# Retention layers of a hybrid decoder step: projection by feature in three fp32r passes, rotation by feature, sample products at four groups of rows

## The chip, the cores and the metric

One core of one Trainium2 chip runs the whole program. The metric is the device time of one execution in microseconds. Engines are named as in the profile: PE is TensorE (PEld its weight loads), DVE VectorE, ACT ScalarE, POOL GpSimd, SP the engine that issues most transfers.

## The reference

One inference step of four layers, for a prompt of 512 tokens and for 8 samples of one token each: retention, sparse attention, gated delta rule, retention. The change concerns the retention layers 0 and 3. Their mixer, cut to what matters:

```python
def retention_mixer(h, w_in, gn, w_out, S0, q0):          # h: (B, T, 1024), w_in: (1024, 6144)
    z = h @ w_in                                          # q, k: 8 heads x 128; v, gate: 8 heads x 256
    q, k, v, gate = ...
    q = rotary(q, pos)
    k = rotary(k, pos) * (R_DK ** -0.5)
    o, S = retention_chunked(q, k, v, log_gamma, S0)      # chunks of 128 tokens
    o = group_norm_heads(o, gn)
    return (o * jax.nn.silu(gate)) @ w_out, S

# per head and chunk
att = (qi @ ki.T) * dec
o = att @ vi + (qi * exp(g)) @ S
S = S * exp(gl) + (ki * exp(gl - g)).T @ vi
```

For a sample the chunk is one token: its state of 128 x 256 is decayed, the outer product of its k and v is added, and its q is multiplied with the new state. Outputs are the tokens' results and all states.

## The kernel before

The program is written out stage by stage, with semaphores by hand; each engine's order is its code's. A layer is: the former layer's output projection, `norm_and_transpose` (the normed tokens turned so that features lie on partitions, `hT`), and the mixer. Layer 2 keeps `hT` as two fp32r tensors, `h_high` and `h_low`, rounded value and remainder, and multiplies them with weights split in the same way, in three passes (low weight by high token, high by low, high by high). Layers 0, 1 and 3 keep `hT` in fp32.

`retention` works head by head. `slots` runs nine slots: the first projects head 0 alone; then in each slot the attention steps of head h are mixed with the projection of head h+1; the last has only attention steps. On PE `project(q, s, i)` makes one of seven pieces: four token blocks of 128 tokens x 512 features (q, k, v; tokens on the partitions of the result), the samples' 768 features (`SAMPLES`, on four groups of columns), and twice 128 gate features x 512 tokens. Between them stand `turn` (q and k transposed), `supplements` (k and v to the chunk's state), `scores`, `outer` (eight products, one per sample, of an 8-row k masked to that sample with the samples' v), `outputs`, `sample_outputs` (eight products, one per sample, each on a q masked to one sample, summed in one bank) and `turn_outputs`. The two projection banks `P0` and `P1` alternate; PE waits for ACT to have copied a bank (`z_copied`) before it fills it again.

ACT copies the banks to `z`, applies SiLU to the gates, copies the turned q and k, and takes the square root of the group norm. DVE rotates q and k tile by tile, prepares k and q for the products, masks, updates the states and applies the norm and the gates. POOL has nothing in this stage. SP loads a head's weights (3 MB) two heads ahead once the head in that slot is projected, stores and loads the samples' states (1 MB each way per head), and waits in its queue for each.

Of the kernel before, what the change touches and what calls it, by code (L numbers as in the profile page):

```python
# [13 lines left out]
P = 128  # L14
# [6 lines left out]
DB = 8  # L21
# [66 lines left out]
def norm_and_transpose(nc, m, layer, split=False):  # L88

    with Stage(nc) as ctx:  # L90
# [23 lines left out]
        def _(act):  # L114
# [7 lines left out]
            for t in range(TT):  # L122

                act.wait_ge(tp_ready, t + 1)
                n = P if t < NT else DB
                if split and t == NT:
# [161 lines left out]
def retention(nc, m, layer, state_in, state_prompt, state_sample, w_heads, head_consts):  # L288
    with Stage(nc) as ctx:
# [3 lines left out]
        w = sb("w", [P, 2, KM, RW])  # L293
        hc = sb("hc", [P, 2, RC])
        rope = sb("rope", [P, TT, 2, 2 * RK])
        d8 = sb("d8", [P, DB, DB])
        e8 = sb("e8", [DB, DB, P])
        state = sb("state", [P, 2, DB, RV])
        rot = sb("rot", [P, TT, 2 * RK])
        t1 = sb("t1", [P, 2, 2 * RK])  # L300
        t2 = sb("t2", [P, 2, 2 * RK])
        z = sb("z", [P, 2, TT, 512])
        gs = sb("gs", [DB, 2, RV])
        qT = sb("qT", [P, NT, P])
        kT = sb("kT", [P, NT, P])
        qgT = sb("qgT", [P, NT, P])
        kd = sb("kd", [P, NT, RK])
        km = sb("km", [DB, DB, RK])
        qm = sb("qm", [P, DB, DB])
        qs = sb("qs", [P, DB])  # L310
# [12 lines left out]
        w_first = [sem(f"w_first{i}") for i in range(4)]  # L323
        w_in, hc_in = [sem("w_in0"), sem("w_in1")], [sem("hc_in0"), sem("hc_in1")]
        st_in, st_out = [sem("st_in0"), sem("st_in1")], [sem("st_out0"), sem("st_out1")]
        c_in, z_ready, z_copied = sem("c_in"), sem("z_ready"), sem("z_copied")
        qk_ready, q_copied, k_copied = sem("qk_ready"), sem("q_copied"), sem("k_copied")
        rot_ready, kd_ready, qm_ready, qg_ready = sem("rot_ready"), sem("kd_ready"), sem("qm_ready"), sem("qg_ready")
# [6 lines left out]


        SAMPLES, GATE, UNITS = NT, NT + 1, NT + 3
        bank = lambda s, i: PB[(s + i) % 2]

        def slots(eng, slot):  # L340


            slot(None, None, 0, 0)
            with eng.Fori(0, RH // 2 - 1) as pair:
                slot(2 * pair, 0, 2 * pair + 1, 1)
                slot(2 * pair + 1, 1, 2 * pair + 2, 0)
            slot(RH - 2, 0, RH - 1, 1)
            slot(RH - 1, 1, None, None)

        def heads(eng, body):  # L350
            with eng.Fori(0, RH // 2) as pair:
                for s in range(2):
                    body(pair, s, 2 * pair + s)

        @block.sync
        def _(sp):

            for i in range(4):
                k = slice(i * KM // 4, (i + 1) * KM // 4)
                sp.dma_start(w[:, 0, k], w_heads[0][:, k]).then_inc(w_first[i], 16)  # L360
            sp.dma_start(rope[:], m.c_rope).then_inc(c_in, 16)
            sp.dma_start(d8[:], m.c_d8).then_inc(c_in, 16)
            sp.dma_start(e8[:], m.c_e8).then_inc(c_in, 16)

            for s in range(2):
                if s > 0:
                    sp.dma_start(w[:, s], w_heads[s]).then_inc(w_in[s], 16)
                sp.dma_start(hc[:, s], head_consts[s]).then_inc(hc_in[s], 16)
                sp.dma_start(state[:, s], state_in[:, s].rearrange("b k v -> k b v")).then_inc(st_in[s], 16)
            with sp.Fori(0, RH // 2 - 1) as pair:  # L370
                for s in range(2):
                    h = 2 * pair + s

                    sp.wait_ge(z_ready, (h + 1) * UNITS)
                    sp.dma_start(w[:, s], row4(w_heads[bass.ds(h + 2, 1)])).then_inc(w_in[s], 16)

                    sp.wait_ge(state_new, h + 1)
                    sp.dma_start(state_sample[:, bass.ds(h, 1)].rearrange("b a k v -> k (b a) v"),
                                 state[:, s]).then_inc(st_out[s], 16)
                    sp.wait_ge(S_ready, h + 1)  # L380
                    sp.dma_start(row(state_prompt[0, bass.ds(h, 1)]), S[:, NT - 1]).then_inc(S_out, 16)
                    sp.wait_ge(st_out[s], pair * 16 + 16)
                    sp.wait_ge(os_ready, h + 1)
                    sp.dma_start(state[:, s], state_in[:, bass.ds(h + 2, 1)].rearrange("b a k v -> k (b a) v")
                                 ).then_inc(st_in[s], 16)

                    sp.wait_ge(og_ready, h + 1)
                    sp.dma_start(hc[:, s], row(head_consts[bass.ds(h + 2, 1)])).then_inc(hc_in[s], 16)
            for s in range(2):
                h = RH - 2 + s  # L390
                sp.wait_ge(state_new, h + 1)
                sp.dma_start(state_sample[:, h].rearrange("b k v -> k b v"), state[:, s]).then_inc(st_out[s], 16)
                sp.wait_ge(S_ready, h + 1)
                sp.dma_start(state_prompt[0, h], S[:, NT - 1]).then_inc(S_out, 16)
                sp.wait_ge(st_out[s], 16 * (RH // 2))
            sp.wait_ge(S_out, 16 * RH)

        @block.tensor
        def _(pe):
            def project(q, s, i):  # L400

                if q is None:
                    return

                first = isinstance(q, int) and q == 0
                if i == 0 and not first:
                    pe.wait_ge(w_in[s], q * 8 if s == 0 else (q + 1) * 8)
                    pe.wait_ge(z_copied, q * UNITS)
                elif i > 0:
                    pe.wait_ge(z_copied, q * UNITS + i - 1)  # L410
                z_bank = bank(s, i)
                if i < SAMPLES:
                    for k in range(KM):
                        if first and i == 0 and k % (KM // 4) == 0:
                            pe.wait_ge(w_first[4 * k // KM], 16)
                        last = nc.tensor.matmul(z_bank[:], m.hT[:, k, i * P:(i + 1) * P], w[:, s, k, 0:512],  # L416
                                                start=(k == 0), stop=(k == KM - 1))
                elif i == SAMPLES:

                    for k in range(KM):  # L420
                        for j in range(4):
                            last = nc.tensor.matmul(z_bank[32 * j:32 * j + DB, 0:RQ], m.hT[:, k, SEQ:TOK],
                                                    w[:, s, k, j * RQ:(j + 1) * RQ], start=(k == 0), stop=(k == KM - 1))
                else:

                    at = 512 + (i - GATE) * P
                    for k in range(KM):
                        last = nc.tensor.matmul(z_bank[:], w[:, s, k, at:at + P], m.hT[:, k, 0:SEQ],  # L428
                                                start=(k == 0), stop=(k == KM - 1))
                last.then_inc(z_ready, 1)  # L430

            def turn(h, s):

                pe.wait_ge(rot_ready, h + 1)
                pe.wait_ge(og_ready, h)
                for c in range(NT):
                    nc.tensor.transpose(X[0][:, c * P:(c + 1) * P], rot[:, c, 0:RK], m.ident[:])
                    nc.tensor.transpose(X[1][:, c * P:(c + 1) * P], rot[:, c, RK:2 * RK], m.ident[:])
                nc.tensor.transpose(X[2][:, 0:DB], rot[0:DB, NT, 0:RK], m.ident[0:DB, 0:DB]).then_inc(qk_ready, 1)

            def supplements(h, s):

                pe.wait_ge(kd_ready, h + 1)
                pe.wait_ge(k_copied, h + 1)
                pe.wait_ge(qg_ready, h + 1)
                for c in range(NT):
                    last = nc.tensor.matmul(X[1 + c // 2][:, (c % 2) * RV:(c % 2 + 1) * RV], kd[:, c],
                                            z[:, s, c, 2 * RK:512], start=True, stop=True)
                last.then_inc(sup_ready, 1)

            def scores(h, s):

                pe.wait_ge(q_copied, h + 1)
                for c in range(NT):
                    last = nc.tensor.matmul(X[0][:, c * P:(c + 1) * P], kT[:, c], qT[:, c], start=True, stop=True)
                last.then_inc(att_ready, 1)

            def outer(h, s):

                pe.wait_ge(S_ready, h + 1)  # L460
                for b in range(DB):
                    last = nc.tensor.matmul(OUTER[b // 2][:, (b % 2) * RV:(b % 2 + 1) * RV], km[:, b],
                                            z[0:DB, s, NT, 2 * RK:512], start=True, stop=True)
                last.then_inc(outer_ready, 1)

            def outputs(h, s):

                pe.wait_ge(att_masked, h + 1)
                for c in range(NT):
                    o = o_banks[c // 2][:, (c % 2) * RV:(c % 2 + 1) * RV]  # L470
                    last = nc.tensor.matmul(o, att[:, c], z[:, s, c, 2 * RK:512], start=True, stop=(c == 0))
# [4 lines left out]
            def sample_outputs(h, s):  # L476
# [3 lines left out]
                for b in range(DB):  # L480
                    last = nc.tensor.matmul(X[1][0:DB, 0:RV], qm[:, b], state[:, s, b], start=(b == 0), stop=(b == DB - 1))
                last.then_inc(os_ready, 1)

            def turn_outputs(h, s):

                pe.wait_ge(y_ready, h + 1)
                for f in range(2):
                    for c in range(NT):
                        nc.tensor.transpose(X[3 + f][:, c * P:(c + 1) * P], y[:, c, f * P:(f + 1) * P], m.ident[:])
                    last = nc.tensor.transpose(X[2][:, f * DB:(f + 1) * DB], y[0:DB, NT, f * P:(f + 1) * P],  # L490
# [2383 lines left out]
```

## Time and profile before

| | |
|---|---|
| time, median of 3 runs | 4388.77 us (4382.15 to 4397.94) |
| profiled execution | 4388.66 us |
| its span, first to last instruction | 4387.0 us |
| mean granted TensorE clock | 0.907 |
| PE busy | 3796.1 us, 87% |
| DVE busy | 1747.6 us, 40% |
| ACT busy | 1126.8 us, 26% |
| POOL busy | 326.5 us, 7% |
| retention stage of layer 0 (28.60 to 549.10) | 520.50 us, PE busy 504.42 |
| retention stage of layer 3 (3749.25 to 4266.78) | 517.53 us, PE busy 501.03 |

The two retention stages are 24% of the span. The times of single instructions in rows overlap, since matmuls are pipelined: how fast a series runs is read from the differences of start times. Each fp32 product is two instructions of PE in the trace; fp32r products and transposes are one.

### The profile page before, as it was taken

The page shows a single profiled execution, that of the slowest core. Times are in us where ns is not written, and L with a number is a line of the kernel's source. Part 1 is how long each engine was busy: PE and PEld are TensorE (multiplying, and loading weights), DVE is VectorE, ACT ScalarE, POOL GpSimd, SP SyncE. Part 2 cuts the span into 40 slices and gives each one's busy share as a digit, 9 for nine tenths or more (in the row PEclk, how much of TensorE's full clock was granted, in tenths as well). Part 3 has the DMA queues.
Part 4 walks back from the last instruction along what each step waited for, and adds up shares of the span by engine and source line. Part 5 has one row for each costly group of instructions (what it writes and reads, how often), then busy time and mean ns, then how long its engine had stood idle before and what let it go on. Part 6 is the DMA issues. An engine that isn't in the chain of part 4 may idle for free. (4 is left out here: it accounts for less than half of the span.)

```text
span 4387.0 us, 58293 instructions
## 1 busy us (share of the span) xinstructions
PE 3796.1 (87%) x21973; PEld 2738.5 (62%) x21973; DVE 1747.6 (40%) x3737; ACT 1126.8 (26%) x2312; POOL 326.5 (7%) x322
## 2 busy tenths in 40 slices
PE   7999996899877777878879799999899869899988
PEld 3555473444465566766656688888888857455546
DVE  2332332100035553343332466666666633233332
ACT  1111122212124442232222333333333322111111
POOL 0000000000000001212110021111211110000000
PEclk9999998999878888888989799999999999999989
DMA  4222025122100004424322211111111102422212
GB/s 179 91 72 99 23 101 241 58 89 104 49 13 1 0 0 161 147 96 176 110 104 91 77 50 47 50 52 41 51 50 46 46 12 101 163 88 100 72 56 87
DMA packets 125319, 350.19 MB, mean 80 GB/s; under 512 B 10170, under 2 KB 66026, under 8 KB 120010
## 3 DMA queue, kind: packets, MB, share of 16 engines
q1 hardware_dynamic: 119442, 331.13, 21.2%
q0 software_dynamic: 5696, 16.50, 1.1%
q8 instruction: 132, 2.16, 0.2%
q14 instruction: 49, 0.40, 0.0%
HBM read 300.00 MB, written 64.72 MB: 83 GB/s over the span
## 5 line engine op out<-in xcount | busy, mean ns | idle before, releaser
L416 PE MATMUL r_P<-r_w,hT 128*128 128x512 f32 x1024 | 483.8, 629 | 11.2 <-DMA r_w<-in_l_w_in 11.2
L416 PEld LDWEIGHTS r_P<-r_w,hT 128*128 128x128 f32 x1024 | 200.8, 201 | 260.2 <-issue 248.2
L2128 PE MATMUL g_P<-h_high,g_w_low 128*128 128x260 f32 x1024 | 323.7, 316 | 10.1 <-DVE g_w_low L2512 10.1
L766 PE MATMUL np_Z<-a_w,hT 128*128 128x512 f32 x640 | 290.2, 611 | 24.8 <-DMA a_w<-in_l_w_in 22.1
L2128 PE MATMUL g_P<-h_low,g_w_high 128*128 128x260 f32 x1024 | 299.4, 292 | 0.0
L2128 PE MATMUL g_P<-h_high,g_w_high 128*128 128x260 f32 x1024 | 298.8, 292 | 0.0
L254 PE MATMUL o_acc<-o_w_low,o_og_high 128*128 128x512 f32 x512 | 211.2, 412 | 38.8 <-DVE o_w_low L231 38.8
L766 PEld LDWEIGHTS np_Z<-a_w,hT 128*128 128x128 f32 x640 | 124.1, 198 | 173.4 <-issue 173.4
L1451 PE MATMUL s_SA<-s_XT,a_w 128*128 128x252 f32 x1024 | 219.5, 377 | 6.6 <-ACT s_XT L1547 6.6
L428 PE MATMUL r_P<-hT,r_w 128*128 128x512 f32 x512 | 224.0, 595 | 0.0
L1451 PEld LDWEIGHTS s_SA<-s_XT,a_w 128*128 128x128 f32 x1024 | 193.9, 190 | 31.0 <-ACT s_XT L1547 8.3
L2128 PEld LDWEIGHTS g_P<-h_high,g_w_low 128*128 128x128 f32 x1024 | 203.3, 198 | 15.4 <-issue 13.7
L2128 PEld LDWEIGHTS g_P<-h_low,g_w_high 128*128 128x128 f32 x1024 | 203.8, 199 | 0.2 <-issue 0.2
L254 PE MATMUL o_acc<-o_w_high,o_og_low 128*128 128x512 f32 x512 | 203.4, 397 | 0.0
L2128 PEld LDWEIGHTS g_P<-h_high,g_w_high 128*128 128x128 f32 x1024 | 203.2, 198 | 0.0
L254 PE MATMUL o_acc<-o_w_high,o_og_high 128*128 128x512 f32 x512 | 202.6, 396 | 0.0
L2065 POOL TENSOR_TENSOR g_BT<-g_tk,g_lvl 128x512 f32<-128x512 f32 x96 | 127.5, 1328 | 888.9 <-DVE g_tk L2602 457.5
L2211 PE MATMUL g_X<-g_cT,g_BT 128*128 128x128 f32 x768 | 124.0, 311 | 58.3 <-DVE g_cT L2622 43.7
L428 PEld LDWEIGHTS r_P<-hT,r_w 128*128 128x128 f32 x512 | 96.0, 190 | 115.7 <-issue 115.5
L523 ACT COPY r_z<-r_P 128x512 f32<-128x512 f32 x64 | 37.5, 586 | 504.7 <-PE r_P L416 504.7
L2620 DVE TENSOR_TENSOR g_cT<-g_cT,g_X 128x512 f32<-128x512 f32 x96 | 65.7, 684 | 233.5 <-PE g_X L2221 177.7
L2211 PEld LDWEIGHTS g_X<-g_cT,g_BT 128*128 128x128 f32 x768 | 106.1, 214 | 72.2 <-issue 45.5
(492 smaller groups left out, 6788.7 us busy)
## 6 DMA issues: line engine op xcount, KB each, us to landing
r_w<-in_l_w_in SPq DMA_DIRECT2D x14, 3072.0 KB, 10.2
g_w<-in_l_w_in SPq DMA_DIRECT2D x66, 512.0 KB
o_w<-in_l_w_out SPq DMA_DIRECT2D x64, 512.0 KB, 3.7
a_w<-in_l_w_in SPq DMA_DIRECT2D x14, 2048.0 KB
r_state<-in_state_l_ret SPq DMA_DIRECT2D x16, 1024.0 KB, 5.3
out<-r_state SPq DMA_DIRECT2D x16, 1024.0 KB, 4.5
s_B<-in_cache_l_cmp SPq DMA_DIRECT2D x32, 512.0 KB, 5.7
s_A<-in_cache_l_cmp SPq DMA_DIRECT2D x32, 512.0 KB
```

The source lines that it names most:

```text
L254: last = nc.tensor.matmul(acc[:, y % BANKS], og[:, k, t * P:(t + 1) * P], wt[:, slot, kk], start=(k == 0 and wt is w_low), stop=(k == KI - ...
L416: last = nc.tensor.matmul(z_bank[:], m.hT[:, k, i * P:(i + 1) * P], w[:, s, k, 0:512], start=(k == 0), stop=(k == KM - 1))
L428: last = nc.tensor.matmul(z_bank[:], w[:, s, k, at:at + P], m.hT[:, k, 0:SEQ], start=(k == 0), stop=(k == KM - 1))
L523: nc.scalar.copy(z[:, s, i], z_bank[:]).then_inc(z_copied, 1)
L766: last = nc.tensor.matmul(Z[:, t % 2], m.hT[:, k, t * P:(t + 1) * P], w[:, s, k], start=(k == 0), stop=(k == KM - 1))
L1451: last = nc.tensor.matmul(SA[:, c * G4 * N:(c + 1) * G4 * N], a.w1[:, c * CL + l], window_rows(XT[:, c * G4:(c + 1) * G4], l, N), start=(l ...
L2065: nc.gpsimd.tensor_tensor(b.BT[:, li % 2], b.LT, lvl[:, li + 1:li + 2].to_broadcast([P, NT, P]), ALU.mult).then_inc(bts_ready[e], 1)
L2128: end = nc.tensor.matmul(PB[half][:, 0:TOK // 2], wt[:, slot, k], h[:, k, parts[half]], start=(k == 0 and wt is w_low), stop=(k == KM - 1 ...
L2211: last = nc.tensor.matmul(X[e][0][:, t * P:(t + 1) * P], b.BT[:, li % 2, t], b.T[:, t], start=True, stop=True)
L2620: last = nc.vector.tensor_tensor(b.U, b.U, four(X[e][1][:]), ALU.subtract)
```

## The change

1. The normed tokens of layers 0 and 3 are kept as `h_high` and `h_low`, as in layer 2, and include the samples (520 tokens).
2. The projection is by feature for everything: a head is six units of 128 features (q, k, two of v, two of gate), each in two halves of 260 tokens, each half in eight steps of three fp32r passes. Samples have no products of their own any more. Weights come in units of 512 KB through a ring of three; ACT rounds a unit to `w_high`, POOL subtracts to get `w_low`.
3. A unit is laid among the attention steps in parts: `fill(first, last)` counts 48 parts per head, of six passes each.
4. q and k come out with features on partitions. ACT copies them a second time with the halves of features exchanged (`zsw`), and DVE rotates a whole head in three passes over 2 x 520 values. `turn` now transposes k, v and the samples' k and v instead of q and k; v is copied to `v` by ACT, k is scaled from PSUM by DVE.
5. Samples: k and v of samples 2j and 2j+1 lie on partitions 32j and 32j+1 (`sT` keeps them at every 32nd column before the transpose). `outer` makes eight products, each of two rows of one of the four groups of rows, into four banks. `sample_outputs` makes eight products with two columns each, on four groups of columns, two in a sum. The samples' gates lie in `ogT` with the others.
6. SP's queue: unit loads stand between the stores and loads of the states. DVE in a slot: the steps of head h up to `y`, then the rotation of head h+1, then the gates of head h.

```diff
             def outer(h, s):
                 pe.wait_ge(S_ready, h + 1)
-                for b in range(DB):
-                    last = nc.tensor.matmul(OUTER[b // 2][:, (b % 2) * RV:(b % 2 + 1) * RV], km[:, b],
-                                            z[0:DB, s, NT, 2 * RK:512], start=True, stop=True)
+                pe.wait_ge(km_ready, h + 1)
+                for i in range(2):
+                    for j in range(4):
+                        rows = slice(32 * j, 32 * j + 2)
+                        last = nc.tensor.matmul(OUTER[j][:, i * RV:(i + 1) * RV], km[rows, i], stok[rows, 0:RV],
+                                                start=True, stop=True)
...
             def sample_outputs(h, s):
-                for b in range(DB):
-                    last = nc.tensor.matmul(X[1][0:DB, 0:RV], qm[:, b], state[:, s, b], start=(b == 0), stop=(b == DB - 1))
+                for i in range(2):
+                    for j in range(4):
+                        last = nc.tensor.matmul(X[1][32 * j:32 * j + 2, 0:RV], qm[:, j, i], state[:, s, 2 * j + i],
+                                                start=(i == 0), stop=(i == 1))
...
+            def project(q, first, last):
+                for n in range(first, last):
+                    i, half, part = n // 8, n // 4 % 2, n % 4
+                    u, s = unit(q, i), i % RRING
+                    if n % 8 == 0:
+                        pe.wait_ge(low_ready, u + 1)
+                    if part == 0 and not (isinstance(u, int) and u == 0):
+                        pe.wait_ge(z_copied, 2 * u - 1 + half)
+                    for k in range(2 * part, 2 * part + 2):
+                        for wt, h in ((w_low, m.h_high), (w_high, m.h_low), (w_high, m.h_high)):
+                            end = nc.tensor.matmul(PB[half][:, 0:HALF], wt[:, s, k], h[:, k, parts[half]],
...
+                    if part == 3:
+                        end.then_inc(z_ready, 1)
...
                 mix(turn)
-                project(q, r, 0)
+                fill(0, 5)
                 mix(supplements, scores)
-                project(q, r, 1)
+                fill(5, 12)
                 mix(outer)
-                project(q, r, 2)
+                fill(12, 17)
                 mix(outputs, sample_outputs)
-                project(q, r, 3)
-                project(q, r, SAMPLES)
+                fill(17, 30)
                 mix(turn_outputs)
-                project(q, r, GATE)
-                project(q, r, GATE + 1)
+                fill(30, 8 * RU)
...
+            def high(q, i):
+                u, s = unit(q, i), i % RRING
+                act.wait_ge(w_in[s], 16 * (2 * q + i // RRING) + 16)
+                if not (isinstance(u, int) and u < RRING):
+                    act.wait_ge(z_ready, 2 * (u - RRING) + 2)
+                nc.scalar.copy(w_high[:, s], w[:, s]).then_inc(high_ready, 1)
...
+            def low(u, s):
+                pool.wait_ge(high_ready, u + 1)
+                nc.gpsimd.tensor_tensor(w_low[:, s], w[:, s], w_high[:, s].bitcast(F32), ALU.subtract
+                                        ).then_inc(low_ready, 1)
...
+            def slot(h, s, q, r):
+                if q is not None:
+                    for i in range(2):
+                        load_unit(q, i)
+                if h is not None:
+                    store(h, s)
+                if q is not None:
+                    for i in range(2, 5):
+                        load_unit(q, i)
+                if h is not None and not (isinstance(h, int) and h >= RH - 2):
+                    load(h, s)
+                if q is not None:
+                    load_unit(q, 5)
```

PE in a mixed slot of the kernel before, from the first projection piece to the third: `L416` is `project`, `L447` `supplements`, `L455` `scores`, `L462` `outer`; xN counts products.

```order
L416 MATMUL r_P<-r_w,hT 128x512 x8
L447 MATMUL r_X<-r_z,r_kd 128x256 x4
L455 MATMUL r_X<-r_qT,r_kT 128x128 x4
L416 MATMUL r_P<-r_w,hT 128x512 x8
L462 MATMUL r_X<-r_z,r_km 128x256 x8
L410 REGISTER_ALU
L416 MATMUL r_P<-r_w,hT 128x512 x8
```

The same place in the changed kernel and on to the samples' outputs: `L437` is `project`, `L463` `supplements`, `L471` `scores`, `L481` `outer`, `L490` and `L492` `outputs`, `L501` `sample_outputs`.

```order
L437 MATMUL r_P<-h_high,r_w_low 128x260
L437 MATMUL r_P<-h_low,r_w_high 128x260
L437 MATMUL r_P<-h_high,r_w_high 128x260
L463 MATMUL r_X<-r_v,r_kd 128x256 x4
L471 MATMUL r_X<-r_rot 128x128 x4
...
L481 MATMUL r_X<-r_stok,r_km 128x256 x8
...
L490 MATMUL r_X<-r_v,r_att 128x256 x2
L492 MATMUL r_X<-r_S,r_qgT 128x256
...
L501 MATMUL r_X<-r_state,r_qm 2x256 x8
```

The steps keep their places between pieces of the projection; the pieces are now rows of three passes, 30 of them (5 parts) ahead of the supplements, 42 to the outer products, 30 to the outputs, 78 to the turned outputs and 108 after.

ACT at the start of a mixed slot of the kernel before: the copies of the turned k and q (`L541`, `L542`), then of the projection's banks.

```order
L541 COPY r_kT<-r_X 128x512
L542 COPY r_qT<-r_X 128x512
L520 ISA
L523 COPY r_z<-r_P 128x512
L520 REGISTER_ALU
L523 COPY r_z<-r_P 128x512
```

And in the changed kernel: turned v and samples (`L572`, `L573`), the banks of unit 0 (`L554` to `L556`), and the rounding of a unit three ahead (`L545`).

```order
L572 COPY r_v<-r_X 128x512 x2
L573 COPY r_stok<-r_X 128x384
L552 ISA
L554 COPY r_zsw<-r_P 64x260
L555 COPY r_zsw<-r_P 64x260
L556 COPY r_zqk<-r_P 128x260
...
L545 CAST r_w_high<-r_w 128x1024
```

Between two copies that PE waits for there now stands, after every second half, a rounding of weights, which itself waits for a transfer.

## Rows read from the trace of the kernel before

**Rows 1.** The page's first part: busy us, share of the span, instructions.

```profile
PE 3796.1 (87%) x21973; PEld 2738.5 (62%) x21973; DVE 1747.6 (40%) x3737; ACT 1126.8 (26%) x2312; POOL 326.5 (7%) x322
```

**Rows 2.** Windows: stretch, length, busy by engine, granted clock, DMA share, GB/s.

```profile
28.60:80.05 51.45, 46.97 (x161) 20.91 (x161) 9.04 (x24) 5.64 (x11) 0.00 (x0) 0.93 0.52 196
143.44:205.19 61.75, 61.75 (x242) 31.65 (x241) 20.55 (x56) 8.81 (x16) 0.00 (x0) 0.97 0.25 90
164.76:168.20 3.44, 3.44 (x6) 1.38 (x6) 2.72 (x4) 0.00 (x0) 0.00 (x0) 0.53 0.00 0
```

**Rows 3.** Timeline of PE in one mixed slot: start us, us, engine, line.

```profile
143.44 0.27 PE L437 MATMUL r_X<-ident,r_rot 128*128 128x128 f32 x1
...
144.56 7.13 PE L416 MATMUL r_P<-r_w,hT 128*128 128x512 f32 x16
151.53 1.89 PE L447 MATMUL r_X<-r_z,r_kd 128*128 128x256 f32 x8
...
161.11 3.71 PE L462 MATMUL r_X<-r_z,r_km 8*128 8x256 f32 x16
164.76 8.83 PE L416 MATMUL r_P<-r_w,hT 128*128 128x512 f32 x16
173.43 1.03 PE L471 MATMUL r_X<-r_z,r_att 128*128 128x256 f32 x4
...
176.54 3.62 PE L481 MATMUL r_X<-r_state,r_qm 128*8 128x256 f32 x16
180.09 7.13 PE L416 MATMUL r_P<-r_w,hT 128*128 128x512 f32 x16
187.16 2.79 PE L422 MATMUL r_P<-r_w,hT 128*8 128x192 f32 x64
...
191.36 14.00 PE L428 MATMUL r_P<-hT,r_w 128*128 128x512 f32 x32
205.19 0.27 PE L437 MATMUL r_X<-ident,r_rot 128*128 128x128 f32 x1
```

**Rows 4.** Timeline of PE in layer 2's projection, cold and warm.

```profile
2472.27 0.56 PE L2128 MATMUL g_P<-h_high,g_w_low 128*128 128x260 f32 x1 [10.15 <-DVE g_w_low L2512]
...
2475.66 0.34 PE L2128 MATMUL g_P<-h_high,g_w_low 128*128 128x260 f32 x1
...
2552.07 0.28 PE L2128 MATMUL g_P<-h_high,g_w_high 128*128 128x260 f32 x1
...
2553.15 0.28 PE L2128 MATMUL g_P<-h_high,g_w_high 128*128 128x260 f32 x1
```

**Rows 5.** One line of layer 1: count, ns min/median/max, first and last start.

```profile
L984 PE MATMUL nc_BI<-a_peT,a_w x128: 342/352/352, 1200.8 to 1227.9; 128*128 128x1 f32 x128
```

**Rows 6.** Timeline of PE behind eight-row products of layer 2.

```profile
2592.07 2.05 PE L2269 MATMUL g_X<-g_us,g_km 8*128 8x128 f32 x16
...
2595.86 1.06 PE L2203 MATMUL g_X<-ident,g_BT 128*128 128x128 f32 x4
...
2662.43 0.60 PE L2203 MATMUL g_X<-ident,g_BT 128*128 128x128 f32 x4
```

**Rows 7.** Two lines: a GpSimd product, a ScalarE rounding, as rows 5.

```profile
L2065 POOL TENSOR_TENSOR g_BT<-g_tk,g_lvl x96: 1260/1292/2179, 2529.2 to 3580.5; 128x512 f32<-128x512 f32 x96
L214 ACT CAST o_w_high<-o_w x64: 1039/1050/1056, 552.9 to 4354.8; 128x1024 fp32r<-128x1024 f32 x64
```

**Rows 8.** Timeline of the last slot of layer 0.

```profile
533.94 3.62 PE L481 MATMUL r_X<-r_state,r_qm 128*8 128x256 f32 x16
...
543.59 1.11 PE L489 MATMUL r_X<-ident,r_y 128*128 128x128 f32 x4 [6.03 <-DVE r_y L636]
```

**Rows 9.** The page's DMA issues: count, KB each, us from issue to landing.

```profile
o_w<-in_l_w_out SPq DMA_DIRECT2D x64, 512.0 KB, 3.7
```

**Rows 10.** VectorE's subtraction in layer 2's norm, as rows 5.

```profile
L145 DVE TENSOR_TENSOR h_low<-n_tp,h_high x5: 224/1218/1225, 2418.1 to 2427.6; 128x1024 fp32r<-128x1024 f32 x4, 128x64 fp32r<-128x64 f32 x1
```

More of the change, by code:

```diff
@@ L125, in _ @@
                 n = P if t < NT else DB
-                if split and t == NT:
+                if layer == 2 and t == NT:
                     nc.scalar.copy(m.h_samples[:], tp[:, t % 2, :, 0:n])
@@ L334, in retention @@
         block = ctx.enter_context(nc.Block())
-        SAMPLES, GATE, UNITS = NT, NT + 1, NT + 3
-        bank = lambda s, i: PB[(s + i) % 2]
+        parts = (slice(0, TOK // 2), slice(TOK // 2, TOK))
+        HALF = TOK // 2
         def slots(eng, slot):
             slot(None, None, 0, 0)
-            with eng.Fori(0, RH // 2 - 1) as pair:
+            slot(0, 0, 1, 1)
+            with eng.Fori(1, RH // 2) as pair:
+                slot(2 * pair - 1, 1, 2 * pair, 0)
                 slot(2 * pair, 0, 2 * pair + 1, 1)
-                slot(2 * pair + 1, 1, 2 * pair + 2, 0)
+            slot(RH - 1, 1, None, None)
@@ new lines, in unit, with _, load_unit, store @@
+        def unit(q, i):
+            return RU * q + i
+        @block.sync
+        def _(sp):
+            for i in range(RRING):
+                sp.dma_start(w[:, i], w_units[i]).then_inc(w_in[i], 16)
+            sp.dma_start(rope[:], m.c_rope).then_inc(c_in, 16)
+            sp.dma_start(pair_rows[:], m.c_pair).then_inc(c_in, 16)
+            for s in range(2):
+                sp.dma_start(hc[:, s], head_consts[s]).then_inc(hc_in[s], 16)
+                sp.dma_start(state[:, s], state_in[:, s].rearrange("b k v -> k b v")).then_inc(st_in[s], 16)
+            def load_unit(q, i):
+                sp.wait_ge(low_ready, unit(q, i) + 1)
+                sp.dma_start(w[:, i % RRING], row4(w_units[bass.ds(unit(q, i) + RRING, 1)])).then_inc(w_in[i % RRING], 16)
+            def store(h, s):
+                sp.wait_ge(state_new, h + 1)
+                sp.dma_start(state_sample[:, bass.ds(h, 1)].rearrange("b a k v -> k (b a) v"),
+                             state[:, s]).then_inc(st_out[s], 16)
+                sp.wait_ge(S_ready, h + 1)
+                sp.dma_start(row(state_prompt[0, bass.ds(h, 1)]), S[:, NT - 1]).then_inc(S_out, 16)
+            def load(h, s):
+                sp.wait_ge(st_out[s], (h - s) * 8 + 16)
+                sp.wait_ge(os_ready, h + 1)
+                sp.dma_start(state[:, s], state_in[:, bass.ds(h + 2, 1)].rearrange("b a k v -> k (b a) v")
+                             ).then_inc(st_in[s], 16)
+                sp.wait_ge(og_ready, h + 1)
+                sp.dma_start(hc[:, s], row(head_consts[bass.ds(h + 2, 1)])).then_inc(hc_in[s], 16)
+            def slot(h, s, q, r):
[11 more added lines that the diff above has]
+                    load_unit(q, 5)
+            slot(None, None, 0, 0)
+            slot(0, 0, 1, 1)
+            with sp.Fori(1, RH // 2 - 1) as pair:
+                slot(2 * pair - 1, 1, 2 * pair, 0)
+                slot(2 * pair, 0, 2 * pair + 1, 1)
+            slot(RH - 3, 1, RH - 2, 0)
@@ L395, in _ @@
+            for s in range(2):
                 sp.wait_ge(st_out[s], 16 * (RH // 2))
             sp.wait_ge(S_out, 16 * RH)
+        @block.gpsimd
+        def _(pool):
+            nc.gpsimd.memset(sT[:], 0.0)
+            nc.gpsimd.memset(qm[:], 0.0).then_inc(cleared, 1)
+            def low(u, s):
+                pool.wait_ge(high_ready, u + 1)
+                nc.gpsimd.tensor_tensor(w_low[:, s], w[:, s], w_high[:, s].bitcast(F32), ALU.subtract
+                                        ).then_inc(low_ready, 1)
+            for u in range(RRING):
+                low(u, u)
+            with pool.Fori(0, RH) as q:
+                for i in range(RU):
+                    low(unit(q, i) + RRING, i % RRING)
@@ L398, in _ @@
         @block.tensor
         def _(pe):
[L400 to L430, printed above, removed]
@@ L439, in turn @@
-                nc.tensor.transpose(X[2][:, 0:DB], rot[0:DB, NT, 0:RK], m.ident[0:DB, 0:DB]).then_inc(qk_ready, 1)
+                    nc.tensor.transpose(X[0][:, c * P:(c + 1) * P], rot[:, s, 1, c * P:(c + 1) * P], m.ident[:])
+                for c in range(NT):
+                    for f in range(2):
+                        at = (c % 2) * RV + f * P
+                        last = nc.tensor.transpose(X[3 + c // 2][:, at:at + P], vT[:, f, c * P:(c + 1) * P], m.ident[:])
+                last.then_inc(tok_ready, 1)
@@ L548, in slot, with leave @@
             def slot(h, s, q, r):
+                def leave(i, half):
+                    if q is not None:
+                        projected(q, i, half)
                 if h is not None:
                     turned(h, s)
-                for i in range(3):
-                    projected(q, r, i)
+                for i in range(2):
+                    leave(i, 0)
+                    leave(i, 1)
+                leave(2, 0)
                 if h is not None:
                     root(h, s)
-                for i in range(3, UNITS):
-                    projected(q, r, i)
+                leave(2, 1)
+                for i in range(3, RU):
+                    leave(i, 0)
+                    leave(i, 1)
+            act.wait_ge(cleared, 1)
+            for u in range(RRING):
+                high(0, u)
             slots(act, slot)
@@ L643, in head, with slot @@
                     nc.vector.scalar_tensor_tensor(og, X[3 + f][:], g, og, ALU.mult, ALU.mult)
-                    last = nc.vector.tensor_scalar(m.ogT[:, bass.ds(2 * h + f, 1), SEQ:TOK].rearrange("p a n -> p (a n)"),
-                                                   X[2][:, f * DB:(f + 1) * DB], g, None, ALU.mult)
+                    og = m.ogT[:, bass.ds(2 * h + f, 1), SEQ:TOK].rearrange("p a (j i) -> p (a j) i", i=2)
+                    yT = X[2][:, f * P:(f + 1) * P].rearrange("p (j r) -> p j r", r=32)[:, :, 0:2]
+                    last = nc.vector.scalar_tensor_tensor(og, yT, g, og, ALU.mult, ALU.mult)
                 last.then_inc(og_ready, 1)
-            heads(dve, head)
+            def slot(h, s, q, r):
+                if h is not None:
+                    mix(h, s)
+                if q is not None:
+                    turn(q, r)
+                if h is not None:
+                    gate(h, s)
+            slots(dve, slot)
 def row4(ap):
```

238 lines of the change are left out of this document (103 added, 135 removed).

## The prediction

> **What bounds the kernel now.** I read the page's first part, then the stage windows, then TensorE's timeline inside one slot of a retention layer. TensorE is busy 87% of the span [rows 1]. In a retention slot (one head's attention steps mixed with the next head's projection) it is busy all 61.75 us of 61.75, while VectorE works 20.55, ScalarE 8.81 and GpSimd nothing [rows 2]. So in the two retention layers TensorE's instruction stream is the time, and another engine matters only if it makes TensorE wait. A layer is: one slot with projection alone (window 28.60 to 80.05: 51.45 long, 46.97 of it TensorE busy, so 4.48 of waiting for the first weights [rows 2]), seven mixed slots, and one slot with attention alone.
>
> The mixed slot from 143.44 to 205.19 falls into [rows 3], by differences of starts: turn 1.12 (9 transposes); projection block 0 6.97; supplements, scores and block 1 9.58, of which 2.6 are the supplements and scores if block 1 is as long as block 0; outer products 3.65 (16 instructions with 8 rows); block 2 8.67; outputs 3.11; sample outputs 3.55; block 3 7.07; sample projection and turned outputs 4.20 (the former 2.7 of it by its duration); gates 13.83. Sum 61.75. Block 2 has the same 16 instructions as block 0 and takes 1.70 longer: right behind the 8-row outer products the granted clock is 0.53 for 3.44 us [rows 2], the lower of the two levels, 1.2 GHz. The projection with its samples is 6.97+6.98+8.67+7.07+2.7+13.83 = 46.2 us of the slot, 75%.
>
> **Projection: fp32 to three fp32r passes.** Before, one head takes 96 instructions of 512 columns at about 0.435 us (6.97/16) plus 64 small sample instructions. After, it takes 6 units x 8 k x 2 halves x 3 passes = 288 instructions of 260 columns, samples included. The same form runs in layer 2: at full clock nine of them start 1.08 us apart (2552.07 to 2553.15), 0.120 each; in the cold first unit the first sixteen start from 2472.27 to 2475.66, 0.22 apart [rows 4]. At 0.120: 288 x 0.120 = 34.6, and about 0.1 more at each of six switches between projection and attention work, 35.2. That is 11.0 less than 46.2, or 9.3 without the slow clock of block 2.
>
> **TensorE's other steps in a mixed slot.** Turn: 15 transposes of the kind that took 1.12 for nine, at 0.11 each 1.65, with the switch 1.8. Supplements, scores and outputs have the same shapes: 2.62 and 3.11. Sample outputs: two products on each of four column groups instead of eight on one. Sample projection shows what four column groups do: 64 instructions of 192 columns in about 2.7 us, 0.042 each [rows 3], where one such instruction alone would take 0.160 (192 columns in the proportion of 256 columns to the 0.222 of rows L481 is 0.167). So I take a quarter of 3.55, with a switch 0.95; if nothing overlapped it stays 3.55. Turned outputs: ten transposes of 0.11, 1.2 instead of 1.5.
>
> **Outer products on four row groups: the price no row shows.** There are 16 instructions as before, with 2 rows each, but with weights of 128 columns. Upper bound 3.65, as now. Lower bound a quarter, 0.95. What may hold them up is loading weights: the products with one column on 128-column weights spread 128 starts over 27.1 us [rows 5], 0.213 each, which I read as 256 cycles of the lower clock, 1.2 GHz: an engine this thinly used was near it in layer 2 too, where the cold projection took 0.22 for 260 columns [rows 4]; at full clock it would be 0.107. If weight loads don't overlap each other, 16 x 0.107 = 1.7. I take 1.8, near the lower end, because it is built from a row for that very load.
> The Trainium skill (TensorE: Matmul & The Clock Gate, "Measured speedup vs the span model") gives 3.07 times for four row groups, which would make 3.65/3.07 = 1.2 of it and the layer's seven slots 4 us shorter each layer. No row of this case has row groups, so the trace doesn't decide here.
>
> **The slow clock after it.** In layer 2 a group of 16 eight-row products about 2 us long is followed by four transposes of 1.06 once and of 0.60 once [rows 6]: the clock fell after one and not after the other. With outer products as short as that I take half of the 1.7 us: 0.9 (0 to 1.7 in the range).
>
> **Sum of a mixed slot**: 35.2 + 1.8 + 2.6 + 1.8 + 0.9 + 3.1 + 0.95 + 1.2 = 47.6. Against 61.75 that is 14.1 less, and there are 14 such slots: 198 us.
>
> **What else is new, and whether TensorE waits for it.** Splitting the weights: per unit ScalarE rounds 128x1024 (1.05) and GpSimd subtracts; its 128x512 subtraction-like row takes 1.29, so 2.6 for twice the size [rows 7]. A unit is read by TensorE for 48 x 0.12 = 5.8 us, and the ring holds three, so from the end of a unit there are 11.5 us until its slot is needed; rounding, subtracting and ScalarE's copies need about 5. Hidden. Without that cover each unit would cost its 3.7 us. ScalarE works 8.81 in a slot now [rows 2]; the six rounds add 6.3, and if its narrower copies doubled all the rest it would be at 24 of 47.6. VectorE loses the tile-wise rotations and gains three passes 1040 wide (1024 wide is 1.22 [rows 10]), 3.7: it stays near or below its 20.55. ScalarE blocks on its square root behind 12 projection parts; TensorE has 13 parts (9.4 us) between sample outputs and turned outputs, and in the last slot the chain from the end of the sample outputs to the first transpose of y is 543.59 - 537.5 = 6.1 [rows 8]. Hidden, with 3 us to spare; what would be late next is the transposing of y. SP: the units 5 and the next head's 0 and 1 are queued behind the 1 MB state store, which itself waits for the new state. A transfer of a unit's size, 512 KB, lands 3.7 us after issue [rows 9], the store before it moves twice that; together some 8 to 10 us after the state, and the first of these units is rounded by ScalarE about 7 us after it and needed 15 later. Half hidden at worst: ScalarE may stand a few us with nothing of TensorE's due yet.
>
> **Lead-in and end of a layer.** The norm stage gets five subtractions on VectorE between its products, four of 1.22 and one of 0.22 [rows 10]: about +4.8. The first projection waits for DMA, round and subtraction: 3.7 from issue to landing [rows 9], then 1.05 + 2.6 [rows 7] + 0.2 of handing over, 7.6 instead of 4.5: +3.1. The first slot takes 34.6 plus the cold start of layer 2's first unit (fifteen times 0.1), 36.2 instead of 46.97: -10.8. Attention alone: sample outputs 3.62 [rows 8] become 1, the outer products lose 1, the multiplication by the samples' gate goes (a few tenths), turning costs 1 more: -3.0. Together -5.9 a layer, -12 for two.
>
> **Total**: 198 + 12 = 210. The profiled execution took 4388.66 us for a span of 4387.0, practically the median of 4388.77. So 4388.7 - 210 = 4179.
>
> **Rivals.** (a) Row groups gain nothing and the clock falls after every outer group: 1.85 + 0.8 more per slot, 14 x 2.65 = 37: 4216. For it: no row shows row groups. Against: column groups do overlap here. This is the case in which that part doesn't do what it says. 13%.
> (b) Weight loads overlap on row groups as well and the clock never falls: 0.6 + 0.9 less per slot, 21 us: 4158. For it: column groups overlap to 0.042 [rows 3]; against: the weight loads of 0.107. 13%. Of the pages, the one quoted from the Trainium skill above (TensorE: Matmul & The Clock Gate) speaks for this case.
> (c) A new wait in each slot, of 2 to 5 us: ScalarE held by a late unit or by the root, then PSUM banks not copied in time (each bank is needed again 2.9 us later, where before it was 7). For it: the thin slack of 3 us. 14 x 2 to 5 = 28 to 70: 4207 to 4249. 11%.
> (d) Slower: in the mixed slots the clock stays at the lower level, because dense products alternate with thin ones. Spacing then 0.22 instead of 0.120 [rows 4], 288 x 0.10 = 29 more per slot, 76 against 61.75: 14 x 14.6 = 204; the first slots add 2 x 27, less the 12 of the ends: about 4635. It decides from a mean granted clock of about 0.7 in the slot. Against: the slot before runs at 0.97 though it too mixes both [rows 2], and layer 2's own projection, between many small products, starts at 0.120 [rows 4]. 3%.
> The forecast itself: 60%.
>
> **How the numbers follow.** 4179 is the likeliest. Its own terms reach 4165 to 4200; down to (b) and up through (a) and half of (c) gives 4148 to 4232. A change of 0.3% (13 us) is about what a measurement can tell from none. Faster: all but (d) and the far tail of (c): 0.95; same 0.01; slower 0.04.
>
> **What would show it.** TensorE busy in mixed slots of 46 to 49 us; 288 L437 instructions at 0.12; L481 16 in about 1.8 (0.95: (b), 3.6: (a)); L501 16 in 1; clock 0.97 or better; GpSimd L415 near 2.6 and no wait of TensorE for it after the first; first projection some 8 us after the layer's first load. Wrong if TensorE shows waits for ScalarE's copies, or GpSimd's subtraction takes more than 8 us.

## The result and the profile after

| | before | changed |
|---|---|---|
| median | 4393.35 us (4382.15 to 4399.94, 4 runs) | 4148.06 us (4132.11 to 4148.94, 4 runs) |
| profiled execution | 4388.66 us | 4132.11 us |

The ratio is 0.9427, 95% interval 0.9405 to 0.9449: 5.7% faster, where 4.8% was forecast. By the ratio that is 4137 us against a forecast of 4179 and a range down to 4148; the time lies just below the range. Two more sets of five runs of the changed kernel (e8 and e11 below) gave 0.9407 (0.9388 to 0.9426) and 0.9429 (0.9412 to 0.9445).

The page's first part after [rows 1]: more weight loads, more GpSimd, less TensorE.

```profile
PE 3531.9 (86%) x24117; PEld 2924.5 (71%) x24117; DVE 1767.6 (43%) x3489; ACT 1272.6 (31%) x2606; POOL 571.8 (14%) x428
```

Windows of the changed kernel, columns as in [rows 2]: layer 0's first slot, one mixed slot, all seven, the last slot with the way to the next projection.

```profile
39.90:76.45 36.55, 36.52 (x288) 36.55 (x289) 9.03 (x8) 13.94 (x28) 16.59 (x7) 0.94 0.53 177
121.75:167.03 45.28, 45.28 (x377) 43.28 (x376) 21.28 (x40) 17.54 (x34) 14.31 (x6) 1.00 0.36 122
76.45:393.49 317.04, 317.04 (x2628) 303.03 (x2627) 149.06 (x280) 122.76 (x238) 100.19 (x42) 1.00 0.35 117
393.49:426.02 32.53, 14.07 (x89) 10.80 (x87) 15.93 (x36) 8.80 (x12) 2.35 (x1) 0.75 0.30 99
```

The same stretches of the kernel before, beside those of [rows 2]: the first mixed slot of layer 0, all seven, the last, and the first mixed slot of layer 3.

```profile
80.05:143.44 63.39, 63.39 (x242) 32.45 (x241) 20.64 (x56) 8.81 (x16) 0.00 (x0) 0.95 0.24 87
80.05:515.56 435.51, 435.51 (x1688) 222.87 (x1687) 143.94 (x392) 61.67 (x112) 0.00 (x0) 0.96 0.22 79
515.56:556.41 40.85, 21.94 (x83) 15.38 (x81) 15.57 (x37) 7.70 (x10) 0.00 (x0) 0.68 0.26 88
3800.78:3860.84 60.06, 60.06 (x242) 31.06 (x241) 20.65 (x56) 8.81 (x16) 0.00 (x0) 1.00 0.26 92
```

TensorE is busy without a gap in both kernels' mixed slots. A slot is 317.04/7 = 45.29 us against 62.22 in the mean of layer 0, and the granted clock is 1.00 in all seven where it was 0.96. In the kernel before, the clock fell in 13 of the 14 mixed slots of the two layers; the last line above is the one without a fall, 60.06 us long. Layer 0 comes out 130.4 us shorter up to the next output projection: 118.5 in the mixed slots, 8.3 in the last, 10.5 in the first, less 6.9 of later start. Layer 3 comes out 127.4 us shorter, from one output projection to the next.

TensorE at the thin steps of one slot (products with two rows or two columns), to be laid beside L462 and L481 of [rows 3]: outer products from 134.73, the next projection from 135.81.

```profile
134.73 1.15 PE L481 MATMUL r_X<-r_stok,r_km 2*128 2x256 f32 x16
135.81 0.39 PE L437 MATMUL r_P<-h_high,r_w_low 128*128 128x260 f32 x1
```

And the samples' outputs of the slot before it, on four groups of columns:

```profile
97.31 1.04 PE L501 MATMUL r_X<-r_state,r_qm 128*2 128x256 f32 x16
98.29 0.39 PE L437 MATMUL r_P<-h_high,r_w_low 128*128 128x260 f32 x1
```

Starts are 1.08 and 0.98 us apart, where the same numbers of instructions took 3.65 and 3.55.

### The profile page after: what moved, and what is told of

Its sections match the earlier page's. It is cut to its first block and busy times, and to the rows that moved or that the text cites. A ratio compares the mean times of both kernels' runs of the same rounds, so it can differ in the third digit from the quotient of the medians.

```text
span 4130.4 us, 63117 instructions
## 1 busy us (share of the span) xinstructions
PE 3531.9 (86%) x24117; PEld 2924.5 (71%) x24117; DVE 1767.6 (43%) x3489; ACT 1272.6 (31%) x2606; POOL 571.8 (14%) x428
## 5 line engine op out<-in xcount | busy, mean ns | idle before, releaser
L437 PE MATMUL r_P<-h_high,r_w_low 128*128 128x260 f32 x1536 | 442.0, 288 | 17.0 <-POOL r_w_low L415 17.0
L437 PE MATMUL r_P<-h_low,r_w_high 128*128 128x260 f32 x1536 | 435.5, 284 | 0.0
L437 PE MATMUL r_P<-h_high,r_w_high 128*128 128x260 f32 x1536 | 435.2, 283 | 0.0
L437 PEld LDWEIGHTS r_P<-h_high,r_w_low 128*128 128x128 f32 x1536 | 291.0, 189 | 28.3 <-issue 28.3
L415 POOL TENSOR_TENSOR r_w_low<-r_w,r_w_high 128x1024 fp32r<-128x1024 f32 x102 | 243.2, 2386 | 485.2 <-ACT r_w_high L545 485.2
L437 PEld LDWEIGHTS r_P<-h_high,r_w_high 128*128 128x128 f32 x1536 | 291.2, 190 | 0.0
L437 PEld LDWEIGHTS r_P<-h_low,r_w_high 128*128 128x128 f32 x1536 | 291.0, 189 | 0.0
```

The costliest lines, as they stand in the source:

```text
L415: nc.gpsimd.tensor_tensor(w_low[:, s], w[:, s], w_high[:, s].bitcast(F32), ALU.subtract).then_inc(low_ready, 1)
L437: end = nc.tensor.matmul(PB[half][:, 0:HALF], wt[:, s, k], h[:, k, parts[half]], start=(k == 0 and wt is w_low), stop=(k == KM - 1 and wt ...
```

## The experiments

Theory A: four groups of rows work at once with their weight loads, and the short thin stretch keeps the clock up. Rivals were that two rows instead of eight, or the kind of product, did it. Slots below are differences of starts of `turn`. Each experiment is compared with the kernel before, run beside it, by a ratio with its 95% interval.

**e1, outer products on one group of rows.**

```diff
-                        rows = slice(32 * j, 32 * j + 2)
+                        rows = slice(0, 2)
```

> The changed kernel with all eight outer products of a head on the first group of rows (partitions 0 and 1 for every pair); the samples' states and outputs are computed from the wrong rows, everything else stays. Theory A (the four groups of rows work at the same time, weight loads included, and the short thin stretch is why the clock no longer falls): the 16 instructions take 3.6 us instead of 1.08 and the clock falls behind them as in the kernel before, so a mixed slot takes 45.3 + 2.5 + 1.7 = 49.5 us and the whole some 55 to 60 us more than the changed kernel. Theory B (the gain came from two rows per product instead of eight): 1.1 us, slot 45.3, no difference. Theory C (length doesn't matter to the clock): slot 47.8, 35 us more.

Measured 4208.5 us, ratio 0.9564 (0.9522 to 0.9605). The seven slots of layer 0 take 50.99, 50.97, 50.96, 50.92, 49.37, 47.86 and 47.87. Timeline of an outer step of the first kind, and windows on it (the second begins at the end of the outer products):

```profile
141.89 4.52 PE L481 MATMUL r_X<-r_stok,r_km 2*128 2x256 f32 x16
```
```profile
141.90:146.30 4.40, 4.40 (x17) 3.23 (x16) 0.00 (x0) 1.11 (x3) 1.74 (x1) 0.81 0.00 0
146.30:152.30 6.00, 6.00 (x31) 5.96 (x31) 2.73 (x4) 0.47 (x2) 0.00 (x0) 0.57 0.35 114
```

The same step in a slot without a fall, and that slot's window:

```profile
344.11 3.72 PE L481 MATMUL r_X<-r_stok,r_km 2*128 2x256 f32 x16
```
```profile
331.12:378.98 47.86, 47.86 (x377) 45.45 (x376) 21.37 (x40) 17.53 (x34) 14.29 (x6) 1.00 0.35 115
```

At full clock the 16 instructions take 3.65 us from the first start to the next step's, as long as with eight rows. One group of rows costs 2.57 a slot where the clock stays (47.86), and the clock falls in five of seven slots (in layer 3 in six of seven), for 1.5 or 3.1 us. Theory A stands on both points, and two rows by themselves save nothing. Four falls cost 3.1, more than the 1.7 expected, and two slots had none.

**e2, samples' outputs on one group of columns.**

```diff
-                        last = nc.tensor.matmul(X[1][32 * j:32 * j + 2, 0:RV], qm[:, j, i], state[:, s, 2 * j + i],
-                                                start=(i == 0), stop=(i == 1))
+                        last = nc.tensor.matmul(X[1][0:2, 0:RV], qm[:, j, i], state[:, s, 2 * j + i],
+                                                start=(i + j == 0), stop=(i + j == 4))
```

> The changed kernel with the eight sample-output products on one group of columns, all summed in one place (the samples' outputs are wrong sums). Theory A (column groups work at the same time): 16 instructions take 3.5 us instead of 0.98, slot 47.9, 36 us more in all, clock stays at 1 because all 128 rows are in use. Rival (the time came from loading weights of eight columns instead of two): about 1 us, slot 45.3.

Measured 4174.5 us, ratio 0.9494 (0.9445 to 0.9543); slots 47.86, the step 3.55, the clock 1.00.

```profile
146.11 3.61 PE L501 MATMUL r_X<-r_state,r_qm 128*2 128x256 f32 x16
```

As expected: column groups are worth 2.57 a slot. No slot of the two layers shows a fall of the clock behind these 3.55 us of products on all 128 rows.

**e3, outer products three times over on four groups.**

```diff
+                for again in range(3):
```

> The changed kernel with the outer products of a head issued three times over, same results. 48 instructions of 0.067, 3.2 us of thin work as long as the kernel before had. If the clock falls by how long the thin stretch is: it falls in each mixed slot, slot 45.3 + 2.15 + 1.7 = 49.2. If four groups at once count as enough work: slot 47.4 and granted clock 1.0.

Measured 4194.9 us, ratio 0.954 (0.9495 to 0.9586). Slots 50.12, 48.56, 50.08, 48.56, 48.54, 47.01, 48.55.

```profile
139.34 2.87 PE L482 MATMUL r_X<-r_stok,r_km 2*128 2x256 f32 x48
```
```profile
142.15:147.38 5.23, 5.23 (x34) 5.23 (x31) 2.72 (x4) 0.51 (x2) 0.00 (x0) 0.67 0.24 81
```

48 instructions take 2.81, 0.058 each: a quarter of 0.228, and less than the 0.107 estimated for one load of 128-column weights [rows 5], so the loads don't stand in line behind each other here. The clock falls in six of seven slots, also with four groups at work (47.01 is the slot without a fall). So it is not enough that the groups work at once: three times the stretch brought the fall back. Length alone doesn't decide either, as e2's longer stretch had none.

**e4, each subtraction on GpSimd twice** (`w_low` written twice with a drain between).

> The changed kernel with each subtraction of a weight unit on GpSimd done twice, with GpSimd drained between. Theory: GpSimd's part is hidden; TensorE's mixed slots stay at 45.3 and only the first unit of each layer comes 2.4 us later, 5 us in all. Rival: the chain from ScalarE's rounding over GpSimd to TensorE has little slack, then up to 6 x 2.4 = 14 us per slot, 200 us in all.

Measured 4147.1 us, ratio 0.9432 (0.9386 to 0.9478), slots 45.3 (one of 45.45), TensorE without a wait in them. GpSimd is hidden, as expected. The first projection of layer 0 starts at 43.33, against 39.93, 40.63 and 40.94 in the three profiles of the changed kernel. VectorE's windows showed something else, below.

**e5, the kernel before with four of eight outer products.**

```diff
-                for b in range(DB):
+                for b in range(0, DB, 2):
```

> The kernel before with only every second outer product of a head (four of eight; half of the samples' states miss theirs, and four products at the start of each layer fill the banks, beside the wait for weights). The outer stretch is 1.8 us instead of 3.65. Theory (the length of the thin stretch decides): the clock falls in some mixed slots or none, their mean is 58.2 (60.05 without a fall, less 1.83) to 59.5. Rival (it falls behind any eight-row products): 58.2 + 2.2 = 60.4 in the mean of the seven slots, against 62.2 now.

Measured 4327.6 us, ratio 0.9837 (0.9795 to 0.988). Seven slots of 58.33, clock 1.00:

```profile
77.40:485.30 407.90, 407.90 (x1630) 207.13 (x1629) 143.91 (x392) 61.40 (x112) 0.00 (x0) 1.00 0.23 84
```

The eight-row stretch is 1.92 us long and the clock never falls in a mixed slot. 1.72 less work a slot (60.05 - 58.33) brought 62.22 - 58.33 = 3.9 in layer 0: more than half was clock. The rival (any eight-row products) is out.

**e6, the kernel before with one product in each thin step.**

```diff
-                for b in range(DB):
+                for b in range(1):
```

> The kernel before with one of the eight outer products and one of the eight sample-output products per head (the samples' states and outputs are incomplete; four products at a layer's start fill the banks). It leaves fp32 projection and thin steps of almost no length: slot 60.05 - 3.2 - 3.1 = 53.8 and no fall of the clock. The changed kernel with thin steps as short would be at 45.3 - 0.9 - 0.9 = 43.5. The theory says that the 10.3 between them is the projection in three passes (9.4) with the smaller steps, and the other 6.6 of the gain of 16.9 is thin work and clock. If the fall of the clock had another cause, the slot stays at 55.5 or more.

Measured 4280.0 us, ratio 0.9729 (0.9688 to 0.977), seven slots of 54.01, clock 1.00. The expectation had 53.8. Seven eighths of the thin work and the clock were 8.2 of 62.22; what is left is the fp32 projection with the other steps.

**e7, two passes.**

```diff
-                        for wt, h in ((w_low, m.h_high), (w_high, m.h_low), (w_high, m.h_high)):
+                        for wt, h in ((w_low, m.h_high), (w_high, m.h_high)):
```

> The changed kernel with two passes instead of three in the retention layers (high weight by low token left out, so with less precision). If TensorE still sets the time: 96 passes of 0.12 less, slot 45.3 - 11.5 = 33.8, 161 us in 14 slots and 23 in the first ones. Rival: the chains beside it come out, first the one from the samples' outputs to the transposes of y (6.1 us, with 6.3 of projection beside it), then ScalarE's copies and weight units: 35 to 38 per slot with TensorE idle.

Measured 3997.7 us, ratio 0.9087 (0.9046 to 0.9129). Slots 33.88, 35.78, 36.15, 38.05, 38.21, 35.93, 35.61. TensorE's waits from 70 to 340 (in total, times, the longest):

```profile
PE r_X L463 <- ACT r_stok L573: 11.9, 7, 2.3
PE r_X L481 <- DVE r_S L641: 1.3, 1, 1.3
```

TensorE set the time, and with a third of the passes gone the next limit shows: the supplements wait up to 2.3 us for ScalarE's copies of v (named by its last, `r_stok`), not for y as the expectation had it. Inside the seven slots these waits are 10.2 us in six. The two longest slots, 38.05 and 38.21, hold the two longest waits, 1.98 and 2.26, and are the only ones in which the granted clock fell (0.96 in both); at 1.7 a fall, what block 2 took longer in [rows 3], that is some 3.4 us more. Waits and falls are most of the 17 us that the seven slots are above 7 x 33.8. The run leaves out a term of the product, so it is a measurement, not a replacement.

**e8, e9: the first unit ahead.** e8 is the changed kernel again, e9 loads, rounds and subtracts unit 0 in the norm stage.

```diff
+                sp.dma_start(ahead.w[:], m.w_in[layer][0]).then_inc(ahead.w_in, 16)
...
+                act.wait_ge(ahead.w_in, 16)
+                nc.scalar.copy(ahead.w_high[:], ahead.w[:]).then_inc(ahead.high_ready, 1)
...
+                pool.wait_ge(ahead.high_ready, 1)
+                nc.gpsimd.tensor_tensor(ahead.w_low[:], ahead.w[:], ahead.w_high[:].bitcast(F32), ALU.subtract
+                                        ).then_inc(ahead.low_ready, 1)
```

> The changed kernel once more, as a partner for the next one and for its own spread: 4130 to 4150, ratio to the kernel before 0.943.

> The changed kernel with the first weight unit of each retention layer loaded, rounded (ScalarE) and subtracted (GpSimd) during the norm stage before it. The first projection then starts right after the stage's start instead of 7.3 us later: up to 14 us less in two layers, less what unit 1 is late (its load, rounding and subtraction take 7.2, unit 0 about 7.5 with its cold start). Theory: 12 to 14 us less than the changed kernel, mixed slots unchanged at 45.3. Rival: the norm stage gets longer by as much, since ScalarE's rounding stands before its copies: 10 or less.

e8 took 4134.9 us, ratio 0.9407 (0.9388 to 0.9426), and e9 4140.0 us, 0.9420 (0.9401 to 0.9439): nothing was gained, and the expectation missed. The projection starts at 34.41 (39.93 before the edit), and then:

```profile
53.14 0.56 PE L451 MATMUL r_P<-h_high,r_w_low 128*128 128x260 f32 x1 [5.47 <-ACT r_zqk L570]
```
```profile
50.79 1.04 ACT L559 CAST a_w_high<-a_w 128x1024 fp32r<-128x1024 f32 x1 [7.67 <-DMA a_w<-in_l_w_in]
```

Unit 3's load stood in SP's queue behind the table and two state loads; ScalarE waited for it ahead of the copy that frees a bank. Neither the late unit 1 nor the norm stage that I had named was the cause.

**e10, e11: the same with unit 3's load first.**

```diff
+            load_unit(0, 0)
             sp.dma_start(rope[:], m.c_rope).then_inc(c_in, 16)
...
+            load_unit(0, 1)
+            load_unit(0, 2)
             for s in range(2):
                 sp.dma_start(state[:, s], state_in[:, s].rearrange("b k v -> k b v")).then_inc(st_in[s], 16)
+                load_unit(0, 3 + s)
```

> As e9, and SP's queue at a layer's start in another order: the fourth unit's load ahead of the rotation table and the two 1 MB state loads, and the next units between these. In e9 ScalarE stood 7.67 us in front of the fourth unit's load and TensorE waited 5.47 us for a bank. Theory (only that load was late): the first projection starts at 34.4 as in e9 and takes 36.5 to 38 us, so each layer is 4 to 5.5 us shorter than the changed kernel, 8 to 11 in all, 0.2 to 0.25%. Rival: the unit loads are still late, first slot 40 us or more, nothing gained.

> The changed kernel again as a partner on the same chip: 4130 to 4150, first slot 36.5, mixed slots 45.3.

e10 took 4129.9 us, ratio 0.9408 (0.9387 to 0.9428), and e11, the changed kernel, 4144.7 us, 0.9429 (0.9412 to 0.9445). The first slot's wait is gone; its mixed slots begin at 72.3, against 76.5, 76.5 and 78.3 in the three profiles of the changed kernel. That is 4 to 6 us in layer 0 in the traces, as expected, but the intervals overlap, and e8 is about as fast as e10 (0.9407 and 0.9408): a gain of the whole kernel is not shown.

## Why the prediction was wrong

**The bound** was right: TensorE's stream was the time and is the time (45.28 busy of 45.28).

**Projection**: 35.2 forecast, 35.0 found (3.69 + 5.20 + 3.68 + 9.44 + 13.00), 0.12 a pass. Turn took 1.55 instead of 1.8, the samples' outputs 0.98 for 0.95, the turned outputs 1.0 for 1.2: right to a few tenths. (The one sample product alone, put at 0.160 there, is 0.167 by its own working; nothing hangs on it.)

**Outer products on four row groups: the step that failed.** I took 1.8 us, from weight loads of 0.107 that don't overlap each other; it is 1.08, and e3 has 0.058 an instruction, so they do. The clock of [rows 5] was read rightly (the granted clock over its 27.1 us is 0.50). What was wrong was to carry it over: its one-column products use all 128 rows, one after another, and these lie on four groups in turn. Together with the clock that never fell this was rival (b), given 13%. Its price took 0.6 for this step; by its own sign of 0.95 us it would have been 0.85, and (b) 4155 instead of 4158. The page quoted there (the Trainium skill, TensorE: Matmul & The Clock Gate, "Measured speedup vs the span model"), with its 3.07 times, is borne out and a little beaten by 3.65/1.08 = 3.4 in the 16 instructions here. The price of this step is 0.7 x 14 = 10 us.

**The slow clock, the second step that failed**: the sum had 0.9 a slot, for a fall in half of them; none fell in 14. In both layers together the clock fell in none of 14 slots with outer products of 1.08 us (the change) or 1.92 (e5), in 12 of 14 with 2.81 (e3), in 11 of 14 with 3.65 on one group (e1), and in 13 of 14 with the 3.65 of the kernel before. Layer 2's two examples [rows 6], about 2 us long, one with a fall and one without, were a poor measure for this slot; why e5's 1.92 never brought one, no run shows. The price is 0.9 x 14 = 13 us.

**The slot before** was taken as 61.75, the steady one; the mean over 14 is 62.0, since in three the clock stayed low longer (63.4) and in one it didn't fall (60.06). That is 3 us.

**The last slot**: 3 forecast, 8.3 found in layer 0. I took 1 us for the outer products; they went from 4.21 to 1.08, since four groups help there as well. The turning cost 0.2 more instead of 1, and more of what follows ran in the higher level (window 0.75 after, 0.68 before). With the first slots (3.6 gained, 2.9 forecast) this makes 12 us for both layers.

The few tenths a slot in the projection, the turns and the turned outputs are 0.65 x 14 = 9 us. Together, less 1 us by which the rest of the program came out longer, that is 46 of the 46.5 us between the forecast saving (210) and the profiled one (256.6). The range ended 10 us below (b) and had no room for the ends being mis-sized on top of it. The rivals with new waits (c), with row groups gaining nothing (a) and with a low clock (d) did not come; the cover for GpSimd and ScalarE was real (e4), though the weight units landed 5.9 us after issue in the median, where 3.7 was taken.

**Where the 16.9 us of a slot in layer 0 come from**: 2.57 row groups (e1 without a fall), 2.57 column groups (e2), 2.2 clock (62.22 less 60.05, which is 61.75 without its 1.70, and 60.06 was found in a slot without a fall; e5). The remaining 9.6 is the projection in three passes with the smaller steps. By differences of starts the projection went from 44.5, without its 1.70, to 35.0, which is 9.5 of it. No run has the changed kernel with an fp32 projection, so this part rests on these starts.

## What to carry to other kernels

When TensorE is busy without a gap, price each edit by the spacing of starts of the same form at full clock; that was right to 1% for the 288 passes. Products with few rows were dear twice here when many stood one after another: by their time, and by the clock behind them. Lay them on groups of rows, make the stretch short, and look at the granted clock behind each (splitting one stretch into several was not run). A row that shows weight loads over all 128 rows is no price for products on different groups of rows: 0.107 was estimated from it and 0.058 measured.

## What the runs showed that I had not expected

GpSimd's subtraction holds up VectorE. The first of the three rotation passes is 2.1 us longer than the third, the same size on the same engine; GpSimd's operation takes 2.4.

```profile
L612 DVE TENSOR_TENSOR r_zsw<-r_zsw,r_rope x16: 1242/3354/3356, 54.9 to 3968.2; 128x1040 f32<-128x1040 f32 x16
L615 DVE TENSOR_TENSOR r_rot<-r_zqk,r_zsw x16: 1241/1243/1244, 59.6 to 3972.8; 128x1040 f32<-128x1040 f32 x16
```

In one slot, GpSimd's operation and that first pass:

```profile
150.38 2.39 POOL L415 TENSOR_TENSOR r_w_low<-r_w,r_w_high 128x1024 fp32r<-128x1024 f32 x1 [6.89 <-ACT r_w_high L545]
150.52 3.35 DVE L612 TENSOR_TENSOR r_zsw<-r_zsw,r_rope 128x1040 f32<-128x1040 f32 x1
```

GpSimd ends at 152.77 and VectorE's pass 1.1 us later, about the time that it takes alone.

In e4, with GpSimd twice as busy, VectorE's busy time over layer 0's seven slots rises from 149.06 to 205.97 us:

```profile
79.52:396.71 317.19, 317.19 (x2628) 303.08 (x2626) 205.97 (x279) 122.81 (x238) 213.95 (x85) 1.00 0.36 117
```

The Trainium skill (SBUF — State Buffer, "SBUF: two separate sides") has such a lock: a VectorE operation with two SBUF inputs and a GpSimd one that reads SBUF exclude each other for the whole instruction. The trace agrees in size, 3354 - 1242 = 2112 ns beside an operation of 2392. In e4 VectorE's copy from `r_rot` to `r_sT`, with one input, takes 2221 ns where it is 172 in the changed kernel. All this costs nothing here only because VectorE has 24 us of 45 to spare.
